# Output tiles beside the heads of the last attention block in an encoder layer on eight cores

### What is the reference?

```python
def encoder_layer(x, c, ...):
    sh1, sc1, g1, sh2, sc2, g2 = split(silu(c) @ w_ada + b_ada, 6)
    h = rmsnorm(x, norm1_g) * (1 + sc1) + sh1
    q, k, v, u = split(h @ w_in, 4)
    q, k = rmsnorm(q, q_norm_g), rmsnorm(k, k_norm_g)    # per head
    a = neighborhood_attention(q, k, v, rpb)             # 8 x 16 window on a 64-wide grid, bias table
    p = multiscale_pool(u, w_pool, pool_scale)
    x = x + g1 * (concat(a, p) @ w_out)
    h = rmsnorm(x, norm2_g) * (1 + sc2) + sh2
    gate, val = split(dwconv3(h @ w_up), 2)
    return x + g2 * ((silu(gate) * val) @ w_down)
# x: 8 x 2048 x 1024 and 2 x 8192 x 1024, 8 heads of 64, feed-forward width 2816, fp32
```

### What was edited?

Tile n of the first eight output tiles is computed in the slot of head n of the last block, its two halves ahead of and behind the head's last scores; the other tiles follow behind the heads, and the barrier between the slots and the output stage is gone. In part 1 the halo tile is moved from the first place to the last. g1 is multiplied into w_out on GpSimd, once in each part, from an fp32 copy; VectorE adds x to the product straight from PSUM; for the first eight tiles GpSimd writes the normalised tile (`keep_xn2`), for the others ScalarE as before. The values of the attention are kept in a ring of 12 tiles and one (`vtile`) in place of 21. Four of the eleven up blocks are converted to bf16 and stored during the slots 21 to 32 of part 0 (`conv`), so that the up stage loads them as plain copies from its start; the others are stored on their second use. The addresses of several buffers move, and in the slots the tiles share one pair of PSUM banks.

```diff
+def out_bank(n):
+    return 2 if n < 8 or n % 2 == 0 else 5
...
+NCONV = 4
+CONV_LOAD = (21, 24, 25, 26, 27, 28, 29, 30)
+CONV_STORE = (23, 26, 27, 28, 29, 30, 31, 32)
...
 def plain_copy(part, n):
-    return part == 1 or n >= 33 or (22 <= n and (n - 22) % 2 == 0)
+    return part == 1 or n >= 22 or n % 11 < NCONV
...
+def vtile(t):
+    return t % 12 if t < 20 else 12
...
+                def out_half(n, half):
+                    s = order[n]
+                    M = 128 if s < 16 else 2
+                    if half == 0:
+                        if n == 0:
+                            pe.wait_ge(g_wo, 8 * (part + 1))
+                            pe.wait_ge(d_qk, q0 + len(QK[part]))
+                            pe.wait_ge(d_u, 20 * part + 20)
+                            pe.wait_ge(a_v, NV_ITEMS[0] * part + NV_ITEMS[part])
+                        elif n <= 8:
+                            pe.wait_ge(d_x1, o0 + n)
...
+                    for kc in range(8):
+                        if kc >= 4:
+                            lhs = catP[:, kc - 4, s * 128:s * 128 + M]
+                        elif s < 16:
+                            lhs = catA[:, kc, s * 128:s * 128 + 128]
+                        else:
+                            lhs = hcat[:, kc, :]
+                        ins = pe.matmul(bank(out_bank(n) + half)[0:M, :], lhsT=lhs,
+                                        rhs=wout[:, kc, half * 512:(half + 1) * 512], start=(kc == 0), stop=(kc == 7))
+                    if half == 1:
+                        ins.then_inc(p_out, 1)
...
+                    if tail >= 2:
+                        transposes2(tail - 2)
                     if sl.uv is not None:
                         uv_half(sl.uv, 0)
                     if sl.head is not None:
                         scores(4 * sl.head + 2)
+                    if tail >= 0:
+                        out_half(tail, 0)
                     if sl.uv is not None:
                         uv_half(sl.uv, 1)
                     if sl.head is not None:
                         scores(4 * sl.head + 3)
+                    if tail >= 0:
+                        out_half(tail, 1)
                     if sl.tr is not None:
                         if last.pp is not None:
                             pe.wait_ge(d_pcat, m0 + last.pp + 1)
...
-                stage_barrier(pe, 1 + 2 * part)
...
+                        out_half(n, 0)
+                        out_half(n, 1)
+                    if part == 1 and n == 8:
+                        pe.wait_ge(d_cat, c0_ + NBH)
+                        pe.wait_ge(a_P, s0 + NUNIT)
+                        halo_scores()
+                    transposes2(n - 2)
+                    if part == 1 and n == 9:
+                        halo_outputs()
+                stage_barrier(pe, 1 + part)
...
+                def x1_sum(n):
+                    M, sc, sr = x1_stat(n)
+                    act.wait_ge(d_x1, o0 + n + 1)
+                    if n >= 4:
+                        act.wait_ge(p_tr2, o0 + n - 3)
+                    act.activation(out=xn2[n % 4][0:M, :], in_=x1[n % 8][0:M, :], func=AF.Square,
+                                   accum_out=sc).then_inc(a_sq2, 1)
...
+                def add_x1(n):
+                    bk = out_bank(n)
+                    M = 128 if out_order(part)[n] < 16 else 2
+                    dve.wait_ge(l_x1[n % 8], 16 * (x1_use[part][n % 8] + n // 8 + 1))
+                    dve.wait_ge(p_out, o0 + n + 1)
+                    dve.tensor_tensor(out=x1[n % 8][0:M, :], in0=ps[0:M, bk * 512:bk * 512 + 1024],
+                                      in1=x1[n % 8][0:M, :], op=ALU.add).then_inc(d_x1, 1)
...
+                    if 0 <= tail < 8:
+                        add_x1(tail)
+                    last = sl
+
+                for n in range(8, NS[part] + 3):
+                    if n < NS[part]:
...
-                        dve.tensor_tensor(out=otmp[n % 2][0:M, :], in0=ps[0:M, bk * 512:bk * 512 + 1024], in1=g1row[0:M, :],
-                                          op=ALU.mult).then_inc(d_otmp, 1)
...
+                def keep_xn2(n):
+                    k = 8 + n % 8
+                    pool.wait_ge(a_rstd2, o0 + n + 1)
+                    pool.tensor_scalar(out=xn2[n % 4], in0=x1[n % 8], scalar1=stat[:, k * 2 + 1:k * 2 + 2],
+                                       scalar2=None, op0=ALU.mult).then_inc(g_xn2, 1)
...
+                        for kc in range(8):
+                            pool.wait_ge(l_wst[kc % 3], 16 * (WST_USE[kc % 3] * part + kc // 3 + 1))
+                            pool.tensor_tensor(out=wout[:, kc, :], in0=wst[kc % 3], in1=g1row,
+                                               op=ALU.mult).then_inc(g_wo, 1)
...
-                    pool.dma_start(out=wout[:, kc, :], in_=wout_v[:, kc, :]).then_inc(l_wout, 16)
...
-                    pool.tensor_tensor(out=x1[n % 8][0:M, :], in0=x1[n % 8][0:M, :], in1=otmp[n % 2][0:M, :],
-                                       op=ALU.add).then_inc(g_x1, 1)
...
+                        for q in range(2 * NCONV):
+                            if CONV_STORE[q] == si:
+                                sp.wait_ge(l_conv[q % 3], 16 * (q // 3 + 1))
+                                sp.dma_start(out=wup_s[q // 2][2 * (q % 2):2 * (q % 2) + 2].rearrange("g p e -> p g e"),
+                                             in_=conv2[q % 3]).then_inc(st_conv[q % 3], 16)
```

More of the change, by code:

```diff
@@ L621, in build_nc @@
         d_cat = sem("d_cat")
-        l_wout = sem("l_wout")
+        l_wst = [sem("l_wst%d" % i) for i in range(3)]
+        g_wo = sem("g_wo")
         l_x1 = [sem("l_x1_%d" % i) for i in range(8)]
@@ L634, in build_nc @@
         st_wdn = sem("st_wdn")
+        l_conv = [sem("l_conv%d" % i) for i in range(3)]
+        st_conv = [sem("st_conv%d" % i) for i in range(3)]
         st_win = sem("st_win")
@@ L790, in outputs @@
                             pe.wait_ge(d_mod, 2)
[L791 to L794, removed]
+                        if bh > 0:
+                            pe.wait_ge(d_cat, c0_ + bh)
                     if h == 0:
@@ L1054, in keep_v @@
                     us = slice(p0, p0 + 16 * nr)
-                    if part == 0 and t in (12, 16):
-                        act.wait_ge(g_ones, t // 4 - 1)
+                    if t in (12, 16):
+                        act.wait_ge(p_PV, s0 + 8 * t - 64)
                     act.wait_ge(p_uv, len(UV[0]) * part + m + 1)
-                    act.copy(out=vaug[us, t, :, :].rearrange("p c (s d) -> p c s d", s=3)[:, :, 0:3:2, :],
+                    act.copy(out=vaug[us, vtile(t), :, :].rearrange("p c (s d) -> p c s d", s=3)[:, :, 0:3:2, :],
                              in_=bank(3)[0:16 * nr, :].rearrange("p (c s d) -> p c s d", c=4, s=2)).then_inc(a_v, 1)
@@ L1100, in halo_dens, with x1_stat, x1_ln, x1_rstd @@
                                    scale=-1.0).then_inc(a_hrd, 1)
+                o0 = before(NS, part)
+                def x1_stat(n):
+                    k = 8 + n % 8
+                    M = 128 if out_order(part)[n] < 16 else 2
+                    return M, stat[0:M, k * 2:k * 2 + 1], stat[0:M, k * 2 + 1:k * 2 + 2]
+                def x1_sum(n):
[5 more added lines that the diff above has]
+                                   accum_out=sc).then_inc(a_sq2, 1)
+                def x1_ln(n):
+                    M, sc, sr = x1_stat(n)
+                    act.wait_ge(a_sq2, o0 + n + 1)
+                    act.activation(out=sr, in_=sc, func=AF.Ln, scale=1.0 / D, bias=epsb[0:M, 0:1]).then_inc(a_ln2, 1)
+                def x1_rstd(n):
+                    M, sc, sr = x1_stat(n)
+                    act.wait_ge(a_ln2, o0 + n + 1)
+                    act.activation(out=sr, in_=sr, func=AF.Exp, scale=-0.5).then_inc(a_rstd2, 1)
                 for t in pre:
@@ L1105, in act_program @@
                     row_rstd(t)
-                act.wait_ge(g_ones, 1 + 3 * part)
+                act.wait_ge(g_ones, 1 + part)
                 last = Slot()
@@ L1330, in dve_program @@
                         normal(last.head)
+                    if tail == 3:
+                        dve.wait_ge(p_qk, q0 + len(QK[part]))
+                        dve.wait_ge(p_uv, u0 + len(UV[part]))
+                        if part == 0:
+                            dve.wait_ge(st_win, 32)
+                            dve.memset(h2T[:, :, 0:1], 0.0)
+                            dve.memset(h2T[:, :, 2049:2050], 0.0)
+                    if tail in (3, 5, 7):
+                        modulate2(tail // 2 - 1, range(4))
                     if sl.head is not None:
                         bias(4 * sl.head + 2)
+                    if tail in (3, 5, 7):
+                        modulate2(tail // 2 - 1, range(4, 8))
                     if sl.uv is not None and UV[part][sl.uv][1] == 'u':
                         keep_u(sl.uv)
-                    if part == 1 and tail == 2:
+                    if sl.head is not None:
```

(145 more changed lines are left out.)

312 lines of the change are left out of this document (135 added, 177 removed).

### What did one profiled run look like?

One profiled execution on the slowest core, in us unless ns is written; L12 is line 12 of the kernel. 1 busy time (PEld: TensorE's weight loads), 2 busy tenths in 40 slices (PEclk: granted clock), 3 DMA queues, 4 the chain that ended last, 5 costly groups with the idle time before them and its releaser, 6 DMA issues.

```text
span 1816.6 us, 38025 instructions; the slowest of 8 cores (1798.7 to 1816.6 us)
## 1 busy us (share of the span) xinstructions
PE 1613.2 (89%) x11517; PEld 1015.8 (56%) x11678; DVE 1151.8 (63%) x2482; ACT 974.1 (54%) x2058; POOL 643.0 (35%) x644
## 2 busy tenths in 40 slices
PE   0599998796989999999876999987989999999997
PEld 0354444354767777777533544433567777777773
DVE  0356767455867777777623687764678777777771
ACT  1356776575645454545415687765766544445450
POOL 5232201063534434343443211012644343444432
PEclk9999999598999999999988999977989999999999
DMA  9995444997999877556442133268754343334311
GB/s 182 200 192 126 140 143 114 235 247 205 160 173 208 182 189 182 167 165 203 152 155 109 59 137 101 90 155 284 256 166 164 132 146 118 140 132 148 122 66 70
DMA packets 112698, 286.88 MB, mean 158 GB/s; under 512 B 8914, under 2 KB 44914, under 8 KB 112244
## 3 DMA queue, kind: packets, MB, share of 16 engines
q0 software_dynamic: 66144, 129.25, 33.8%
q1 hardware_dynamic: 46356, 155.20, 25.2%
HBM read 284.67 MB, written 55.07 MB: 187 GB/s over the span
## 4 chain that ended last, share of the span: by engine, by line
PE 68%; DMA 10%; DVE 7%; issue 5%; ACT 4%; POOL 3%; another core or an unknown queue 1%; DVEq 1%; ACTq 0%; SPq 0%; POOLq 0%
PE ps L975 30%; PE ps L991 14%; PE ps L744 6%; PE ps L726 6%; DMA s_arena<-w_ada 3%; DMA x<-s_arena 3%; PE ps L801 2%; POOL s_arena L1540 2%; PE ps L777 2%; DVE s_arena L1422 2%; DMA s_arena<-w_up 2%; PE ps L817 2%; PE ps L803 1%; DVE s_arena L1366 1%
## 5 line engine op out<-in xcount | busy, mean ns | idle before, releaser
L975 PE MATMUL ps<-s_arena 128*128 128x258 bf16 x5632 | 680.1, 274 | 14.4 <-DVEq L672 6.1
L975 PEld LDWEIGHTS ps<-s_arena 128*128 128x128 bf16 x5632 | 545.7, 98 | 162.7 <-issue 30.6
L1557 POOL TENSOR_TENSOR s_arena<-s_arena 128x256 bf16<-128x256 f32 x352 | 255.6, 726 | 532.5 <-ACT s_arena L1183 453.0
L1402 DVE SCALAR_TENSOR_TENSOR s_arena<-ps,s_convw,s_arena 128x256 f32<-128x256 f32 x704 | 336.5, 478 | 163.2 <-ACT s_arena L1171 163.2
L1171 ACT ACTIVATE s_arena<-ps,s_convb,s_convw 128x256 f32<-128x256 f32 x352 | 198.7, 564 | 442.5 <-PE ps L975 442.5
L1405 DVE SCALAR_TENSOR_TENSOR s_arena<-ps,s_convw,s_arena 128x256 f32<-128x256 f32 x704 | 340.4, 484 | 73.4
L991 PE MATMUL ps<-s_arena 128*128 128x512 bf16 x1307 | 340.0, 384 | 23.3 <-DVE s_arena L1422 14.4
L991 PEld LDWEIGHTS ps<-s_arena 128*128 128x128 bf16 x1408 | 135.8, 98 | 136.8 <-issue 39.6
L1474 POOL TENSOR_SCALAR s_arena<-s_arena,s_stat 128x1024 bf16<-128x1024 f32 x37 | 105.2, 2844 | 273.7 <-ACT s_stat L1030 273.6
L1175 ACT ACTIVATE s_arena<-ps,s_convb,s_convw 128x256 f32<-128x256 f32 x352 | 195.8, 556 | 0.0
L1067 ACT ACTIVATE s_arena<-ps 128x360 bf16<-128x360 f32 (+3 forms) x256 | 132.2, 527 | 78.3 <-DVE ps L1289 50.7
(11 more groups left out here) (97 smaller groups left out, 1459.7 us busy)
## 6 DMA issues: line engine op xcount, KB each, us to landing
s_arena<-wup_s POOLq DMA_DIRECT2D x61, 1024.0 KB, 6.2
s_arena<-rpbT SPq DMA_DIRECT2D x64, 640.0 KB, 4.8
s_arena<-w_up POOLq DMA_DIRECT2D x27, 1024.0 KB, 19.3
s_arena<-xs SPq DMA_DIRECT2D x37, 512.0 KB, 6.3
s_arena<-xp SPq DMA_DIRECT2D x32, 512.0 KB, 8.8
x<-s_arena SPq DMA_DIRECT2D x32, 512.0 KB, 7.8
s_arena<-x SPq DMA_DIRECT2D x32, 512.0 KB, 5.0
wup_s<-s_arena SPq DMA_DIRECT2D x11, 1024.0 KB, 11.0
```

Of the source, the lines that this page charges most:

```text
L975: ins = pe.matmul(bank(2 * st_ + which)[:, 0:258], lhsT=wup2[n % 5][:, kc, which * 256 + j % 2 * 128: which * 256 + j % 2 * 128 + 128], rh ...
L1402: dve.scalar_tensor_tensor(out=buf, in0=bank(2 * st_ + w)[:, 0:256], scalar=cw[:, ch, 0:1], in1=buf, op0=ALU.mult, op1=ALU.add).then_inc(d ...
L1557: pool.tensor_tensor(out=G[:, G_SLOT[k], :], in0=cv[st_], in1=sg[st_], op=ALU.mult).then_inc(g_G, 1)
```

### How fast was the old version?

| | us |
|---|---|
| median of 3 runs | 1825.95 (1823.87 to 1829.81) |
| profiled execution | 1817.72 |
| its span, slowest core (core 0) | 1816.6 |
| spans of the 8 cores | 1798.7 to 1816.6 |
| PE busy | 1613.2 (89%) |
| DVE busy | 1151.8 (63%) |
| ACT busy | 974.1 (54%) |
| POOL busy | 643.0 (35%) |
| mean granted clock, die 0 and die 1 | 0.955, 0.955 |

### What did the forecast say?

It took the last block as bound by waits between TensorE, VectorE and ScalarE, and the output stage as running by itself. Saving 70 us less 24 us gave about 46 us less: 1779 us, between 1757 and 1806.

### Did it help?

New time over old: 0.9922, so faster.

The changed kernel took 1811.75 us (median) where the kernel before took 1825.95 us: a ratio of 0.9922, 95% interval 0.9899 to 0.9945, or 14 us less. The ratios compare executions in which no whole die was longer at a lower granted clock; those in which only a few cores were (at about 0.96) are among them and raise above all the ratios of the first two experiments.

What follows compares the result with a forecast made beforehand.

Steps and rivals of the forecast that it cites:

- the main saving: Output stage behind the heads, both parts: 40 and 44 us in place of 78 and 76, 70 us less.
- the clock: TensorE in the last block, at 0.50 before: if it stays busy it should keep its higher clock.
- two terms on the other side: Longer slots in the last block, 24 us in all; converting four up blocks early, losing about the 3 us it saves.
- the growth of the slots: Last block's heads: a slot takes 7 us for 5.5, 12 us more in each part, 24 us.
- the cost of the conversions: Slots in which four up blocks are converted: about 3 us lost, as much as the conversion may save.
- a gain of 3 us: Waiting for up-block weights: converting four blocks earlier may save 3 us.
- The strongest way to the other side: TensorE stays at the lower clock, slots take 10 us, conversions hold back bias tables: 1835 us; slower overall 0.06.
- its second half: Slots of the conversions: they hold back the bias tables; no size of its own given.

Runs made afterwards that it cites:

- the first two experiments: Changed kernel with no up block converted in the slots, 0.9918 of the kernel before; changed kernel with the conversion's stores issued by GpSimd, 0.9963.

### Why was the prediction right in its direction and wrong in its size?

The forecast was 46 us less, and 14 us less came. The direction, the main saving and the clock were right. Of the two terms on the other side, the growth of the slots was too small, and the cost of the conversions had been set off against a gain of 3 us, so that it counted for nothing, with no row of the trace behind either.

1. *Eight tiles beside the heads shorten the stage behind the heads to about 40 and 44 us.* Nearly right. The change left 45.3 us in part 0 and 50.7 us in part 1, where 79.6 and 79.3 us stood before. Nearly all of the 5.3 and 6.7 us that are missing is one wait: in VectorE's order the modulation of the fourth pair of tiles stands behind the add of tile 10, and TensorE's transposes of tile 8 waited 4.5 us for it. With the modulation put ahead, the stage took 40.0 and 44.7 us, and the kernel 0.9884 of the time before (0.9835 to 0.9933) in place of 0.9922.

2. *A slot of the heads grows from 5.5 to 7 us, 12 us in each part.* The growth was mis-sized, and this is the term that failed in the sum. The stretch of the eight heads, up to the first tile behind them, grew by 20.2 us in part 0 (42.0 to 62.2 us) and by 17.6 us in part 1 (45.4 to 63.0 us). For the kernel before, 5.5 us a head was about right, with the chain behind the last head in it; from head to head it was 4.8 to 5.2 us. For the change, eight slots of 7 us make 56 us, 6 to 7 us too few in each part: the first slot took 9.5 and 10.0 us, the next six 7.4 us each, and from the last head to the tile behind the heads it was about 8.5 us. The forecast had counted VectorE's work (5.5 us) and added 1.5 us for waits without a row for them. What the trace shows in its place is a closed round through four programs in fixed orders: second half of the product, VectorE's add, square and norm on ScalarE ahead of the head's first probabilities, then the last scores, behind which the second half of the next product stands. From one add to the next it is 7.03 us, with VectorE idle for 1.05 us before the add and TensorE for 1.01 us before the scores. Where the modulation of a pair stands ahead of the add on VectorE, in three of the seven rounds, it is 8.1 us. With ScalarE's norm moved behind the probabilities a slot took 6.7 to 6.9 us and the kernel 0.9883 of the time before (0.9851 to 0.9915); TensorE's transposes then waited 4.2 us in all for GpSimd's normalisation of 2.84 us. So the norm makes 0.5 to 0.7 us of the 7.4 us, shown by that edit; the rest of the round is read from the trace and was not taken apart. In the first slot of part 1 TensorE of core 0 stood 2.2 us for VectorE's last normalisation of q and k, and the granted clock was 0.81 from 1200 to 1205 us; what this costs was not tried.

3. *Converting four up blocks early saves 3 us and costs as much.* This step failed outright. From head 8 to head 16 of part 0 every core lost time, 11.3 us in the median (56.2 to 67.5 us), because the bias tables landed after 14.6 us in place of 4.9 us (medians of core 0) and VectorE stood for 17.1 us there (10.5 to 17.1 us on the eight cores, where no core had waited for a table before). Without the conversions the stretch took 56.2 us on all cores, and the tables landed after 4.7 us (core 0). Issuing the stores from GpSimd did not help: the tables landed after 14.2 us and the stretch took 65.5 us. So it was not the order of issue; the DMA engines themselves were full (share 1.08 at 240 to 260 us, where it was 0.45 before). The Trainium skill's "DMA: Bandwidth & Descriptors", section "Issuing engines are not separate DMA queues", says that transfers started by ScalarE, SyncE or GpSimd end up on the same 16 DMA engines and interleave there. By that rule moving the stores saves issue time and no transfer time, and the trace agrees, 14.2 us for 14.6 us.

4. *The gain in the up stage.* The 3 us did not show: the up stage of part 0 took 451.2 us before and 453.0 after, and TensorE waited 0 to 5.5 us for up blocks on the eight cores before and 0 to 9.5 us after. What the conversions are worth shows where they are left out: the up stage of part 0 then took 452.6 us in the median, but 463.2 us on the slowest core, and 459.1 us in the median when the output tiles had been made faster as well. So the 11 us in the slots are not all lost. Leaving the conversions out alone gave 0.9918 (0.9885 to 0.9951) beside 0.9922 (0.9899 to 0.9945), which the intervals do not tell apart.

5. *TensorE should keep its higher clock.* Right: 1.00 in the last block from 1220 to 1240 us, with TensorE busy for 17.0 of 20 us, where it was 0.50 (the 1.2 GHz level) with 13.5 us. The strongest way to the other side that was named, a lower clock and slots of 10 us, did not come; its second half, the conversions holding back the bias tables, did, and while TensorE waited there, from 260 to 280 us, the clock fell to 0.66.

The main cause of the measured 14 us, in one sum: 34.3 and 28.6 us saved behind the heads by moving eight tiles of each part into the slots, 20.2 and 17.6 us lost in those slots, 11.3 us lost to full DMA engines during the conversions, 13.8 us net. With the norm steps moved, the modulation moved and the conversions left out, together, the kernel took 0.9812 (0.9782 to 0.9842), about 34 us below the kernel before; the 12 us that remain to 46 us are the 7 us of the up stage and 5 us in the heads' stretches (57.4 and 59.4 us, where the forecast's 12 us on top of 42.0 and 45.4 us would have been 54.0 and 57.4 us).

### What carries over to other kernels?

When a stage is moved beside a chain that is bound by latency, do not add up the work of the busiest engine: write down the order of each engine's program and follow one round through them, for a wait of one tile can stand behind an instruction of another. Transfers moved to an earlier, seemingly idle stretch must be set against what that stretch loads just in time; read the time to landing of its small loads, not the mean DMA share. A single group of instructions in the wrong place, such as a modulation behind an add, is seen as one distance out of line in the starts of the tiles (8.5 us among 3.9 us here), and cost about 7 us where the whole change had brought 14.

### What was not expected of the hardware?

From 220 to 240 and from 240 to 260 us the mean share of the DMA engines was 0.68 and 0.45 before the change, at 209 and 143 GB/s; the conversions took it to 1.07 and 1.08 at only 274 and 224 GB/s, and the median time to landing of a 640 KB table tripled (4.9 to 14.6 us), with a longest of 25.5 us. At the start of the up stage of the kernel with the conversions left out, the norm steps moved and the modulation moved, from 420 to 500 us, the share stood at 1.09 to 1.14 at 159 to 172 GB/s, so a full share was reached there at a lower rate than in the slots.
